# Hybrid decoder layer on eight cores: searches 1 to 3 placed one group of expert rows later

## The chip, the cores and the metric

The kernel runs on all 8 cores of one Trainium2 chip, every core with its own 64 of the 512 positions. The metric is the device time of the slowest core in microseconds (us). Engine names: PE is TensorE (PEld its weight loads), DVE VectorE, ACT ScalarE, POOL GpSimd, SP SyncE, which here only issues transfers.

## The reference, cut to what matters

An attention group and a short-convolution group make `h`; then comes the channel mixer (PEER), in which the change lies. For each position and each of 8 heads it scores 128 keys on two sides, takes the best 16 of each side, of their sums the best 16 again, and those 16 pairs name 16 of 16,384 experts. An expert is a row `u` and a row `v` of 1,024 numbers each.

```
q = jnp.einsum('bld,df->blf', x, w_query).reshape(B, L, PEER_HEADS, 2, D_KEY // 2)
s1 = jnp.einsum('blhd,nd->blhn', q[..., 0, :], keys1)
s2 = jnp.einsum('blhd,nd->blhn', q[..., 1, :], keys2)
v1, i1 = lax.top_k(s1, PEER_TOPK)
v2, i2 = lax.top_k(s2, PEER_TOPK)
best, flat = lax.top_k(cand, PEER_TOPK)          # cand: all sums v1 + v2
gate = jax.nn.softmax(best, axis=-1)
act = jax.nn.gelu(jnp.einsum('bthkd,btd->bthk', u[eb], xb))
out = jnp.einsum('bthk,bthkd->btd', gb * act, v[eb])
```

The last two lines are nearly all of the traffic: 8 heads x 16 experts for each position, fetched by index.

## The kernel before

**Stages.** Up to about 67 us a core computes the norm, the projections, attention, convolution and the output projection. Then comes the mixer, which takes the rest. Every engine has its instructions written out by hand, in its own order, and semaphores between them. An engine runs its list in order: what stands behind a waiting instruction waits too.

**Tiles of the mixer.** A core has 64 positions and 8 heads. Two heads are laid over 128 partitions (64 positions x 2), so there are 4 passes `p` (PAIRS) of 16 experts, and 64 "rows" in all. Row `i` is one indirect DMA: 128 experts, one for each partition, with `u` and `v` side by side, 8 KB each and 1 MB together. It lands in slot `i % 14` of the tile `ring` (SLOTS = 14, line 61). Rows are worked on in groups (GROUPS, line 73): groups 0 to 6 of 8 rows, then one of 4 and two of 2. Passes 0 to 3 give rows 0 to 15, 16 to 31, 32 to 47 and 48 to 63, that is two groups each.

**A search** (line 602, TensorE) of pass `p`: `query` multiplies hT with `wq` for both sides (32 matmuls; in the trace each is two records), `turn_query` transposes, `score_keys` (line 596) multiplies with the keys. ScalarE's part is `take_query(p)` (line 760): two copies into q_sb, two into qT. Both engines pass the work back and forth.

**A choice** `choose(p)` (line 1065, VectorE) waits for the scores of both sides (`keys_scored`, line 1070), finds the best of them and writes the indices of pass `p` into `expert` in two parts of 8, each with one step of `chosen`.

**A group** `n` then passes through: `dot_rows(n)` (line 1117, VectorE) takes the product of each landed row's `u` with the token, in a fused instruction at line 1122; `gelu_of(n)` (line 781, ScalarE); `weigh(n)` (line 1127, VectorE), one instruction; `diag_of(n)` (line 786, ScalarE), which makes one diagonal matrix for each row; `add_rows(n)` (line 637, TensorE), which multiplies the diagonals with the rows' `v`, two matmuls of 512 columns a row (four records), and counts `v_added` up after each row.

**The transfers** are issued by GpSimd (line 828): row `i` waits for its part of `chosen` (line 825) and, from row 14 on, for its slot: `v_added` of at least `i - 13` (line 827). So `add_rows(n)` frees the slots of rows `8n + 14` to `8n + 21`.

**The order of each list.** VectorE's, which the change leaves as it is:

```
for n in range(len(GROUPS)):
    dot_rows(n)
    weigh(n)
    if n < 3:
        choose(n + 1)
```

with choose(0) ahead of the loop and a few small instructions left out here. TensorE's list before: search 0, some matmuls for the token, the residual and the final gain, search 1, then adds 0, search 2, adds 1, search 3, adds 2 and the rest. ScalarE's: take_query(1) ahead of the loop, take_query(2) and take_query(3) behind diag_of(0) and diag_of(1). `gate_of(p)` (line 777), also ScalarE's, is the softmax's exponential of pass `p` and waits for the whole choice of `p`.

Of the kernel before, what the change touches and what calls it, by code (L numbers as in the profile page):

```python
# [92 lines left out]
def build_program(nc):  # L93
# [19 lines left out]
    with ctx:  # L113
# [109 lines left out]
        def bank(i, half):  # L223
            return Q[i][:, 512 * half:512 * half + 512]
# [117 lines left out]
        def _(pe):  # L342
# [3 lines left out]
            def mm(out, lhsT, rhs, start, stop):  # L346
                return nc.tensor.matmul(out, lhsT, rhs, start=start, stop=stop)  # L347
# [209 lines left out]
            def turn_stream(part):  # L557

                pe.wait_ge(h1_ready, part + 1)
                for j in range(2):  # L560
                    at = PART_D * part + 128 * j
                    last = nc.tensor.transpose(hT_bank[part][:, 128 * j:128 * (j + 1)], h1[:, at:at + 128], ident)  # L562
                last.then_inc(h1_turned, 1)
# [11 lines left out]
            def query(p, side, ks):  # L575
                pe.wait_ge(wq_loaded[p], 16)
                if p:
                    pe.wait_ge(queryT_ready[side], p)
                for n in ks:
                    k = turned_ks[n]  # L580
                    if p == 0:
                        pe.wait_ge(hT_ready, n // 4 + 1)
                    for hh in range(2):
                        at = 256 * hh + 128 * side
                        last = mm(bank(2, side)[64 * hh:64 * hh + 64, 0:128], hT[:, k, :], wq[p][:, k, at:at + 128], n == 0, n == KD - 1)
                if n == KD - 1:
                    last.then_inc(query_done, 1)
# [4 lines left out]
            def turn_query(p, side):  # L592
                pe.wait_ge(query_ready, 2 * p + side + 1)
                nc.tensor.transpose(turned_query(side), q_sb[:, side, :], ident).then_inc(query_turned, 1)  # L594

            def score_keys(p, side):
                pe.wait_ge(queryT_ready[side], p + 1)
                if p:
                    pe.wait_ge(scores_read, p)
                mm(key_bank[side][:, 0:128], qT[:, side, :], keys[:, side, :], True, True).then_inc(keys_scored, 1)  # L600

            def search(p):
                query(p, 0, range(0, KD // 2))
                if p == 0:
                    turn_stream(1)
                    query(p, 1, range(0, KD // 2))
                    pe.wait_ge(ss2_ready, 1)
                    mm(bank(3, 1)[:, 0:1], pair_sum, ss2[:, 0:1], True, True).then_inc(ss2_paired, 1)
                query(p, 0, range(KD // 2, KD))
                query(p, 1, range(KD // 2 if p == 0 else 0, KD))  # L610
                for side in range(2):
                    turn_query(p, side)
                pe.wait_ge(keys_gain_loaded, 32)
                for side in range(2):
                    score_keys(p, side)
# [17 lines left out]
            def keep_warm(cols):  # L633

                mm(bank(2, 1)[:, 0:cols], ident, final_gain[:, 0:cols], True, True)

            def add_rows(n):

                for i in range(*GROUPS[n]):
                    pe.wait_ge(diag_ready, i + 1)  # L640
                    if i < ROWS - TAIL:
                        pe.wait_ge(row_loaded[i % SLOTS], landed(i))
                    elif i < ROWS - 1:
                        pe.wait_ge(tail_loaded[i - ROWS + TAIL], 16)
                    for half in range(2):
                        a = 64 * half
                        at = D + HALF_D * half
                        if i == ROWS - 1:
                            pe.wait_ge(last_loaded[half], 16)
                        last = mm(bank(1, 0)[a:a + 64, :], w_diag[:, i % WSLOTS, :], ring[:, i % SLOTS, at:at + HALF_D], False, i == ROWS - 1)  # L650
                    last.then_inc(v_added, 1)

            search(1)
            for n in range(len(GROUPS)):
                add_rows(n)
                if n < 2:
                    search(n + 2)
                if n == len(GROUPS) - 2:
                    keep_warm(HALF_D)

# [4 lines left out]
        def _(sc):  # L665
            def act(to, src, f, **kw):
                return nc.scalar.activation(to, src, f, **kw)  # L667
# [92 lines left out]
            def take_query(p):  # L760

                for side in range(2):
                    n = 2 * p + side
                    sc.wait_ge(query_done, n + 1)
                    if n == 0:
                        sc.wait_ge(inv2_ready, 1)
                    if p:
                        sc.wait_ge(query_turned, n - 1)
                    act(q_sb[:, side, :], bank(2, side)[:, 0:128], ACT.Copy, scale=ss2[:, 2:3]).then_inc(query_ready, 1)
                for side in range(0 if p else 1, 2):  # L770
                    n = 2 * p + side
                    sc.wait_ge(query_turned, n + 1)
                    if p:
                        sc.wait_ge(keys_scored, n - 1)
                    act(qT[:, side, :], bank(2, side)[:, 128:256], ACT.Copy).then_inc(queryT_ready[side], 1)

            def gate_of(p):
                sc.wait_ge(chosen, PARTS * (p + 1))
                act(gate[:, p, :], best[:, p, :], ACT.Exp, bias=neg_best[:, p:p + 1], accum_out=gate_sum[:, p:p + 1]).then_inc(gate_exp, 1)

            def gelu_of(n):
                p, part = group_at(n)
                sc.wait_ge(part_dotted, n + 1)
                act(acts[:, p, part], dots[:, p, part], ACT.Gelu_apprx_tanh, scale=ss2[:, 2:3]).then_inc(gelu_ready, 1)

            def diag_of(n):

                sc.wait_ge(weight_ready, n + 1)
                for i in range(*GROUPS[n]):
                    p, j = row_at(i)  # L790
                    if i >= WSLOTS:
                        sc.wait_ge(v_added, i - WSLOTS + 1)
                    act(w_diag[:, i % WSLOTS, :], stacked_ident, ACT.Copy, scale=weight[:, p, j:j + 1]).then_inc(diag_ready, 1)
# [2 lines left out]
            sc.wait_ge(final_spread, 1)  # L796
            act(final_gain[:, :], bank(3, 0), ACT.Copy).then_inc(final_ready, 1)
            gate_of(0)
            take_query(1)
            for n in range(len(GROUPS)):  # L800
                gelu_of(n)
                diag_of(n)
                if n < 2:
                    take_query(n + 2)
                if n < 3:
                    gate_of(n + 1)

            bring_table(ACT.Sqrt)
# [422 lines left out]
```

## Time and profile before

| | |
|---|---|
| median of 3 runs | 293.29 us (293.23 to 293.8) |
| the profiled execution, its own time | 293.99 us |
| its span on core 1, the slowest | 292.2 us |
| spans of the 8 cores | 289.6 to 292.2 us |
| PE / DVE / ACT / POOL busy | 178.5 / 154.1 / 67.6 / 63.8 us |
| DMA | 92.22 MB, mean 316 GB/s |
| of it expert rows (queue q0) | 67.11 MB, 68.0% of the span on 16 engines |
| mean granted TensorE clock, core 1 | 0.761 |

The span runs from the first to the last instruction of the core; the profiled execution's own time has what lies around it as well. Busy shares are means over stages with different limits, so the mixer is read by its timelines: there a row has the start, the duration, the operation with its tiles and, in brackets, the idle time before it and what ended that.

### The profile page before, as it was taken

To read this page: it belongs to the slowest core of one execution; us is meant where nothing else is said; L and a number is where in the kernel's file an instruction comes from. 1 tells how busy PE (TensorE), PEld (TensorE's weight loads), DVE (VectorE), ACT (ScalarE), POOL (GpSimd) and SP (SyncE) were. 2 spreads that over 40 slices of the span, in tenths; PEclk is the share of its full clock that TensorE was granted. 3 is DMA by queue.
4 is the path that set the end of the run, shared out by engine and by line. 5 is a ranking of instruction groups with operands and counts; after the bars stand their busy time and mean duration, and the time that the engine had idled before them with its cause. 6 is when DMAs were issued, how large, how long until landed. Compare 5 with 4: busy or idle time off the path is not lost.

```text
span 292.2 us, 2953 instructions; the slowest of 8 cores (289.6 to 292.2 us)
## 1 busy us (share of the span) xinstructions
PE 178.5 (61%) x994; PEld 85.2 (29%) x994; DVE 154.1 (53%) x465; ACT 67.6 (23%) x174; POOL 63.8 (22%) x73
## 2 busy tenths in 40 slices
PE   7999999999932207952982760292085038009684
PEld 3785545657620102530261210120021012002121
DVE  3546656352844338946974894533433443353451
ACT  2336236312300203043005520200030030003114
POOL 0000000000476002700540270064027007204100
PEclk9999999999975555885687585566558559755889
DMA  6999999999999999999999999999999999999960
GB/s 132 303 302 308 335 330 317 333 327 325 320 334 330 326 345 321 329 342 334 340 331 334 336 339 330 339 343 341 330 332 331 335 338 340 334 338 336 325 223 38
DMA packets 15811, 92.22 MB, mean 316 GB/s; under 512 B 2098, under 2 KB 3378, under 8 KB 7092
## 3 DMA queue, kind: packets, MB, share of 16 engines
q0 software_dynamic: 9520, 67.11, 68.0%
q1 hardware_dynamic: 6276, 24.92, 27.1%
q8 instruction: 8, 0.13, 0.2%
q14 instruction: 7, 0.06, 0.1%
HBM read 91.77 MB, written 0.26 MB: 315 GB/s over the span
## 4 chain that ended last, share of the span: by engine, by line
DMA 51%; PE 34%; DVE 5%; ACT 3%; POOL 3%; issue 2%; DVEq 0%
DMA ring<-experts,expert 51%; PE Q L347 32%; DVE ring L1122 3%; POOL ring L828 3%; ACT w_diag L667 1%; PE Q L486 1%; ACT acts L667 1%; DVE weight L1130 1%; PE Q L411 0%; DVE topi L1050 0%; PE Q L562 0%; ACT junk L667 0%; ACT L667 0%; PE Q L460 0%; PE Q L439 0%
## 5 line engine op out<-in xcount | busy, mean ns | idle before, releaser
L347 PE MATMUL Q<-ring,w_diag 128*64 128x512 f32 x256 | 79.5, 788 | 91.9 <-ACT w_diag L667 91.9
L1122 DVE CUSTOM_DVE_ANT_0 ring<-ring,Q 128x1024 f32<-128x1024 f32 x64 | 77.2, 1220 | 89.0 <-DMA ring<-experts,expert 84.8
L828 POOL DMA_INDIRECT ring<-experts,expert x62 | 58.5, 943 | 190.7 <-PE Q L347 105.6
L347 PEld LDWEIGHTS Q<-ring,w_diag 128*64 128x64 f32 x256 | 22.3, 179 | 146.6 <-ACT w_diag L667 111.9
L347 PE MATMUL Q<-wq,hT 128*64 128x128 f32 x256 | 21.3, 295 | 11.9 <-issue 11.9
L667 ACT ACTIVATE acts<-dots,ss 128x8 f32<-128x8 f32 (+2 forms) x10 | 3.0, 299 | 106.7 <-DVEq L1125 106.7
L667 ACT ACTIVATE w_diag<-small_t,weight 128x64 f32<-128x64 f32 x64 | 17.9, 338 | 18.8 <-PE Q L347 15.6
L347 PEld LDWEIGHTS Q<-wq,hT 128*64 128x64 f32 x256 | 16.9, 147 | 16.5 <-issue 16.5
L347 PE MATMUL Q<-w_conv,x 128*32 128x512 f32 (+1 forms) x96 | 16.6, 600 | 0.0
L667 ACT ACT_TABLE_LOAD x12 | 15.4, 1283 | 0.9 <-PEq L1226 0.7
L347 PE MATMUL Q<-w_first_t,x 128*128 128x160 f32 (+2 forms) x96 | 14.1, 324 | 0.0
L347 PEld LDWEIGHTS Q<-w_first_t,x 128*128 128x128 f32 (+1 forms) x96 | 10.9, 171 | 3.6 <-issue 2.7
L667 ACT ACTIVATE q_sb<-Q,ss 128x128 f32<-128x128 f32 x8 | 2.9, 367 | 38.4 <-remote 30.3
L881 DVE TENSOR_SCALAR x<-x,small_t 128x528 f32<-128x528 f32 x8 | 4.0, 495 | 8.2 <-ACT sq L667 8.2
L667 ACT ACTIVATE sq<-x 128x528 f32<-128x528 f32 x8 | 5.1, 643 | 11.1 <-DMA x<-x_cols 8.7
L347 PE MATMUL Q<-junk 128*128 128x512 f32 x8 | 5.9, 911 | 1.5 <-DVE junk L863 1.5
L347 PEld LDWEIGHTS Q<-w_conv,x 128*32 128x32 f32 (+1 forms) x96 | 4.9, 118 | 6.0 <-issue 3.7
L838 POOL DMA_INDIRECT ring<-experts,half_row x3 | 2.8, 936 | 16.3 <-PE Q L347 16.1
L1122 DVE DVE_READ_ACCUMULATOR2_ANT dots<- 128x1 f32 x64 | 5.3, 83 | 0.0
L594 PE MATMUL Q<-small_t,q_sb 128*128 128x128 f32 x8 | 2.9, 365 | 3.4 <-issue 1.8
L667 ACT ACTIVATE probs<-shifted,row_neg 128x528 f32<-128x528 f32 x4 | 2.9, 735 | 7.6 <-DVE row_neg L959 7.6
L347 PE MATMUL Q<-cT,q_lat 128*128 128x264 f32 x16 | 4.4, 399 | 0.0
(200 smaller groups left out, 180.6 us busy)
## 6 DMA issues: line engine op xcount, KB each, us to landing
wq<-w_query SPq DMA_DIRECT2D x4, 2048.0 KB, 24.0
w_conv<-w_conv SPq DMA_DIRECT2D x12, 512.0 KB, 16.1
x<-x_cols SPq DMA_DIRECT2D x8, 264.0 KB, 7.5
w_out_conv<-w_out SPq DMA_DIRECT2D x1, 2048.0 KB, 24.3
w_out_att<-w_out SPq DMA_DIRECT2D x1, 2048.0 KB, 28.5
w_first_t<-w_first SPq DMA_DIRECT2D x8, 208.0 KB, 7.6
ring<-experts,expert POOLq DMA_INDIRECT x62
w_uq_t<-w_uq SPq DMA_DIRECT2D x1, 768.0 KB, 11.7
```

Source lines behind the costliest of these rows:

```text
L347: return nc.tensor.matmul(out, lhsT, rhs, start=start, stop=stop)
L486: nc.tensor.transpose(bank(2, 0)[:, 128 * t:128 * (t + 1)], probs[:, i % 2, 128 * t:128 * (t + 1)], ident)
L594: nc.tensor.transpose(turned_query(side), q_sb[:, side, :], ident).then_inc(query_turned, 1)
L667: return nc.scalar.activation(to, src, f, **kw)
L828: nc.gpsimd.indirect_dma_start(ring[:, n % SLOTS, :], None, experts_d, bass.IndirectOffsetOnAxis(ap=expert[:, p, j:j + 1], axis=0)).then_i ...
L838: nc.gpsimd.indirect_dma_start(ring[:, n % SLOTS, D * h:D * (h + 1)], None, halves_d, bass.IndirectOffsetOnAxis(ap=half_row[:, h, i:i + 1] ...
L881: V.tensor_scalar(x[:, k, 0:L], x[:, k, 0:L], vec(V_G1, k), None, ALU.mult).then_inc(x_ready, 1)
L1122: V.tensor_tensor_reduce(out=ring[:, i % SLOTS, 0:D], in0=ring[:, i % SLOTS, 0:D], in1=Q[0][:, :], scale=1.0, scalar=0.0, op0=ALU.mult, op ...
L1130: V.scalar_tensor_tensor(weight[:, p, part], acts[:, p, part], gate_inv[:, p:p + 1], gate[:, p, part], ALU.mult, ALU.mult).then_inc(weight ...
```

## The change

It moves three calls of `search` on TensorE and the three calls of `take_query` that answer to them on ScalarE, each behind one more group: search 1 from ahead of adds 0 to behind them, search 2 from behind adds 0 to behind adds 1, search 3 from behind adds 1 to behind adds 2. Nothing is added or removed, and the lists of VectorE, GpSimd and SyncE stay as they are.

```
--- before.py
+++ after.py
@@ -650,11 +650,10 @@
                         last = mm(bank(1, 0)[a:a + 64, :], w_diag[:, i % WSLOTS, :], ring[:, i % SLOTS, at:at + HALF_D], False, i == ROWS - 1)
                     last.then_inc(v_added, 1)
 
-            search(1)
             for n in range(len(GROUPS)):
                 add_rows(n)
-                if n < 2:
-                    search(n + 2)
+                if n < 3:
+                    search(n + 1)
                 if n == len(GROUPS) - 2:
                     keep_warm(HALF_D)
 
@@ -796,13 +795,11 @@
             sc.wait_ge(final_spread, 1)
             act(final_gain[:, :], bank(3, 0), ACT.Copy).then_inc(final_ready, 1)
             gate_of(0)
-            take_query(1)
             for n in range(len(GROUPS)):
                 gelu_of(n)
                 diag_of(n)
-                if n < 2:
-                    take_query(n + 2)
                 if n < 3:
+                    take_query(n + 1)
                     gate_of(n + 1)
 
             bring_table(ACT.Sqrt)
```

TensorE's list, from the matmuls of the final gain on: `Q<-wq,hT` are the products of a search, `Q<-small_t,q_sb` its transposes, `Q<-keys_t,qT` its scores, and `Q<-ring,w_diag` the adds, two for each row.

```order
@@ -86,4 +86,5 @@
 L347 MATMUL Q<-h,small_t 64x512 x2
 L347 MATMUL Q<-gain_halves 128x512
+L347 MATMUL Q<-ring,w_diag 64x512 x16
 L347 MATMUL Q<-wq,hT 64x128 x32
 L594 MATMUL Q<-small_t,q_sb 128x128 x2
@@ -97,5 +98,5 @@
 L594 MATMUL Q<-small_t,q_sb 128x128 x2
 L347 MATMUL Q<-keys_t,qT 128x128 x2
-L347 MATMUL Q<-ring,w_diag 64x512 x92
+L347 MATMUL Q<-ring,w_diag 64x512 x76
 L347 MATMUL Q<-final_gain_rows,small_t 128x512
 L347 MATMUL Q<-ring,w_diag 64x512 x4
```

The 8 rows' adds of group 0 now stand ahead of search 1, and so of every search, and the adds behind search 3 are 38 rows' where they were 46.

ScalarE's list, from the copy of the final gain on: `q_sb<-Q` and `qT<-Q` are take_query's copies, `acts<-dots` gelu_of, `w_diag<-` diag_of. Before:

```order
L667 ACTIVATE final_gain_rows<-Q 128x512
L667 ACT_TABLE_LOAD
L667 ACTIVATE gate,gate_sum<-best,neg_best 128x16
L667 ACTIVATE q_sb<-Q,ss 128x128 x2
L667 ACTIVATE qT<-Q 128x128 x2
L667 ACT_TABLE_LOAD
L667 ACTIVATE acts<-dots,ss 128x8
L667 ACTIVATE w_diag<-small_t,weight 128x64 x8
```

And with the change:

```order
L666 ACTIVATE final_gain_rows<-Q 128x512
L666 ACT_TABLE_LOAD
L666 ACTIVATE gate,gate_sum<-best,neg_best 128x16
L666 ACT_TABLE_LOAD
L666 ACTIVATE acts<-dots,ss 128x8
L666 ACTIVATE w_diag<-small_t,weight 128x64 x8
L666 ACTIVATE q_sb<-Q,ss 128x128 x2
L666 ACTIVATE qT<-Q 128x128 x2
L666 ACT_TABLE_LOAD
```

take_query(1) has moved from ahead of group 0's gelu to behind its 8 diagonals; the table load of the gelu stands now right behind the gate of pass 0.

## Rows read from the trace of the kernel before

**Rows 1.** The page: DMA busy share in 40 slices; its chain that ended last.

```profile
DMA  6999999999999999999999999999999999999960
...
DMA 51%; PE 34%; DVE 5%; ACT 3%; POOL 3%; issue 2%; DVEq 0%
```

**Rows 2.** Timeline of VectorE at group 0's end: start us, us, operation, [idle before].

```profile
109.36 1.22 DVE L1122 CUSTOM_DVE_ANT_0 ring<-ring,Q 128x1024 f32<-128x1024 f32 x1 [1.90 <-DMA ring<-experts,expert]
...
111.09 0.23 DVE L1130 SCALAR_TENSOR_TENSOR weight<-acts,gate_inv,gate 128x8 f32<-128x8 f32 x1 [0.20 <-ACT acts L667]
111.23 0.29 DVE L1049 MAX8 topv<-Q 128x8 f32<-128x128 f32 x1
...
114.37 0.29 DVE L1058 TENSOR_REDUCE expert<-hit 128x8 uint32<-128x128 f32 x1
...
120.49 1.21 DVE L1122 CUSTOM_DVE_ANT_0 ring<-ring,Q 128x1024 f32<-128x1024 f32 x1
...
123.91 1.22 DVE L1122 CUSTOM_DVE_ANT_0 ring<-ring,Q 128x1024 f32<-128x1024 f32 x1
```

**Rows 3.** Timeline of VectorE at the ends of groups 1 and 2.

```profile
134.89 1.22 DVE L1122 CUSTOM_DVE_ANT_0 ring<-ring,Q 128x1024 f32<-128x1024 f32 x1 [1.79 <-DMA ring<-experts,expert]
...
136.55 0.23 DVE L1130 SCALAR_TENSOR_TENSOR weight<-acts,gate_inv,gate 128x8 f32<-128x8 f32 x1 [0.42 <-ACT acts L667]
136.69 0.29 DVE L1049 MAX8 topv<-Q 128x8 f32<-128x128 f32 x1
...
146.09 1.21 DVE L1122 CUSTOM_DVE_ANT_0 ring<-ring,Q 128x1024 f32<-128x1024 f32 x1
...
161.97 0.29 DVE L1049 MAX8 topv<-Q 128x8 f32<-128x128 f32 x1
...
171.80 1.21 DVE L1122 CUSTOM_DVE_ANT_0 ring<-ring,Q 128x1024 f32<-128x1024 f32 x1
```

**Rows 4.** Timeline of TensorE: adds of groups 0 and 1, searches 2 and 3.

```profile
111.75 9.96 PE L347 MATMUL Q<-ring,w_diag 128*64 128x512 f32 x32 [12.33 <-ACT w_diag L667]
121.53 2.80 PE L347 MATMUL Q<-wq,hT 128*64 128x128 f32 x38
...
128.61 1.04 PE L347 MATMUL Q<-keys_t,qT 128*128 128x128 f32 x4
137.21 10.67 PE L347 MATMUL Q<-ring,w_diag 128*64 128x512 f32 x32 [7.56 <-ACT w_diag L667]
147.70 2.80 PE L347 MATMUL Q<-wq,hT 128*64 128x128 f32 x38
...
154.65 1.04 PE L347 MATMUL Q<-keys_t,qT 128*128 128x128 f32 x4
```

**Rows 5.** Timeline of GpSimd: the issue of row 14.

```profile
114.01 0.94 POOL L828 DMA_INDIRECT ring<-experts,expert  x1 [20.43 <-PE Q L347]
```

**Rows 6.** Timeline of VectorE: the dots of rows 38 and 39.

```profile
207.50 1.22 DVE L1122 CUSTOM_DVE_ANT_0 ring<-ring,Q 128x1024 f32<-128x1024 f32 x1 [1.92 <-DMA ring<-experts,expert]
...
210.60 1.22 DVE L1122 CUSTOM_DVE_ANT_0 ring<-ring,Q 128x1024 f32<-128x1024 f32 x1 [1.87 <-DMA ring<-experts,expert]
```

**Rows 7.** Transfers by tile: KB each, median us to landing.

```profile
y<-y_sb SPq DMA_DIRECT2D x1, 256.0 KB, 2.0
...
small_t<-small SPq DMA_DIRECT2D x1, 21.5 KB, 2.7
```

**Rows 8.** Timelines of GpSimd and VectorE: row 0's issue and its dot.

```profile
75.70 1.09 POOL L828 DMA_INDIRECT ring<-experts,expert  x1 [74.44 <-DVE expert L1075]
...
87.61 1.22 DVE L1122 CUSTOM_DVE_ANT_0 ring<-ring,Q 128x1024 f32<-128x1024 f32 x1 [4.04 <-DMA ring<-experts,expert]
```

**Rows 9.** Timeline of TensorE: search 1.

```profile
78.22 3.16 PE L347 MATMUL Q<-wq,hT 128*64 128x128 f32 x53
...
94.19 0.37 PE L347 MATMUL Q<-wq,hT 128*64 128x128 f32 x1 [1.83 <-issue]
...
98.06 1.36 PE L347 MATMUL Q<-keys_t,qT 128*128 128x128 f32 x4
```

More of the change, by code:

```diff
@@ L651, in add_rows @@
                     last.then_inc(v_added, 1)
-            search(1)
             for n in range(len(GROUPS)):
                 add_rows(n)
-                if n < 2:
-                    search(n + 2)
+                if n < 3:
+                    search(n + 1)
                 if n == len(GROUPS) - 2:
@@ L798, in _ @@
             gate_of(0)
-            take_query(1)
             for n in range(len(GROUPS)):
@@ L802, in _ @@
                 diag_of(n)
-                if n < 2:
-                    take_query(n + 2)
                 if n < 3:
+                    take_query(n + 1)
                     gate_of(n + 1)
```

## The prediction

> **What bounds the kernel now.** I read the page first. Its DMA row is at 9 tenths from the second slice to the last but two, and its chain puts 51% of the span to the DMA of expert rows [rows 1]. So from about 85 us on the kernel lasts as long as 64 rows of 1 MB take, if the queue never runs dry. The cadence: the dots of rows 15 and 39, each begun when its row landed, stand at 134.89 and 210.60 [rows 3, 6], which is 24 rows in 75.7 us, 3.155 us a row or 25.2 us a group.
>
> The timelines tell what fills the queue. Row 14 can be issued when group 0's first row has been added: the issue stands at 114.01 [rows 5], 2.26 us behind the start of the adds at 111.75 [rows 4]. When group n is weighed, its 8 rows still hold their slots and the other 6 of the ring hold rows on their way. Those 6 last 6 x 3.155 = 18.9 us. What matters is therefore how late each group is weighed; a delay beyond what those 6 cover leaves the DMA empty.
>
> VectorE's list is weigh(n), choose(n + 1), dots(n + 1), weigh(n + 1). Before, a choice begins right behind the weighing (111.09 and 111.23, 136.55 and 136.69) [rows 2, 3], since its search was finished earlier; the next search runs behind the adds (adds at 111.75, search 2 at 121.53, its scores at 128.61) [rows 4] while VectorE chooses for the pass before it.
>
> **The change, part by part.** With the change, choose(n + 1) needs search n + 1, and that stands on TensorE behind adds(n), which need weigh(n). What lay side by side becomes one chain: weigh, adds, search, choice, dots, weigh. The dots stand behind the choice, although rows have landed. Each link has a row of before:
>
> 1. Weighing to the start of the adds: 111.09 to 111.75 and 136.55 to 137.21 [rows 2 to 4], 0.66 us.
> 2. Start of the adds to both scores: 4 score records take 1.04 us, and the first side's are done halfway, 0.52 us in. That is 128.61 + 0.52 - 111.75 = 17.4 us, and 154.65 + 0.52 - 137.21 = 18.0 us [rows 4]. I take 17.7. ScalarE's copies lie inside it.
> 3. The choice: 111.23 to 120.49 and 136.69 to 146.09 [rows 2, 3], so 9.3 us. The third has a few index instructions behind it, 161.97 to 171.80 [rows 3], 9.8 us.
> 4. Dots of 8 landed rows: 120.49 to 123.91 are three intervals of 1.14 us [rows 2]. Seven of them, and from the last dot's start to the weighing 1.7 us (134.89 to 136.55, 109.36 to 111.09) [rows 2, 3]: 9.7 us.
>
> A turn is 0.66 + 17.7 + 9.3 + 9.7 = 37.4 us where the DMA needs 25.2. There are three such turns. Weighings come at 111.1, 148.5, 185.9 and, with the third choice 0.5 longer, at 223.8.
>
> Now the queue. A row issued into an empty queue has no row before, so I bound it. At least it takes the issue (0.94) [rows 5] and its own 3.155: 4.1 us. At most what row 0 took, beside the weights of later searches, from its issue at 75.70 to its dot at 87.61 [rows 8]: 11.9 us. Between them I add 2.0 us to the lower end, the time of the 256 KB store; a 21.5 KB load took 2.7 [rows 7]. So 6.1 us from issue to landing, nearest to the rows of lone transfers.
>
> - Row 16 needs an index of choose(1), written 3.4 us into the choice (111.23 to 114.37 + 0.29) [rows 2]. The choice begins at 111.1 + 0.66 + 17.4 = 129.1, the index is there at 132.5, the row lands at 138.6; by cadence from row 15 it would at 138.0. A pause of 0.6 us.
> - Row 22 needs a slot of adds(1): issue at 148.5 + 0.66 + 2.26 = 151.4, landing 157.5, just what the cadence gives. No pause. The ring's depth swallows the first turn.
> - Row 29 lands at 179.6. Row 30 needs adds(2): issue at 185.9 + 2.92 = 188.8, landing 194.9 in place of 182.7. Pause 12.2 us.
> - Row 37 lands at 217.0. Row 38 needs adds(3): issue 223.8 + 2.92 = 226.7, landing 232.8 in place of 220.1. Pause 12.7 us.
>
> Behind that no choice is left. Rows 32 to 37 are dotted by 223.8 + 6 x 1.14 = 230.6, before row 38 lands, and row 46 is issued near 241, ahead of row 45's landing near 255; from there all goes by cadence as before. Row 38's dot stood at 207.50 [rows 6]; 232.8 - 207.5 = **25.3 us later**, about the sum of the pauses (25.5).
>
> What I cost at nothing: ScalarE's table loads and gate(n + 1), which run beside the dots; the index work of the choices' second halves, since POOL waits for slots by then; the place that search 1 leaves at 78 to 99 us, because TensorE waited 12.33 us for diagonals behind it [rows 4], so adds(0) start no sooner; the end of the kernel, which stands behind the last row as before.
>
> The sum: 293.99 + 25.3 = 319.3 us against the profiled execution. The median of the runs shown is 0.7 lower, 293.29, so I forecast **318.6 us**.
>
> The lone row of 6.1 us can be held against the Trainium skill. "DMA: Bandwidth & Descriptors", section "Anatomy of one DMA — SWDGE (gpsimd) path", puts a DMA at about 2.0 us fixed plus its bytes at 436 GB/s, an estimate of 4.4 us for 1 MB. By it, with the 0.94 of the issue, the row would land 0.8 us sooner and the total would be 317.8. No row of before shows a lone expert row.
>
> **The rivals.**
>
> A. *A search runs thinly.* Search 1 took 78.22 to 98.06, 19.8 us, to its scores, against 7.1 for search 2 (121.53 to 128.61); single records stand 1.8 us apart with idle time put to "issue" [rows 4, 9]. In the new place each search is on the path, so one such search costs 19.8 - 7.1 = 12.7 us more: 331 us, and all three 357. Against it: searches 2 and 3 stood behind adds, as all three do now, and both took 7 us; and TensorE idles longer ahead of the adds than it did. 12%.
>
> The Trainium skill bears on this: "Runtime: NRT & Kernel Launch", section "Instruction fetch mechanics", says that a sequencer fetches its instructions ahead and that the fetch is mostly hidden. By that rule alone no search would be thin and A has no chance. Search 1's row does not fit it well if its idle time is fetching, which no row shows.
>
> B. *The turns are shorter.* At search 1's first pace (53 records in 3.16 us) [rows 9] against 38 in 2.80 [rows 4], 64 records save 0.9 us; the 7.1 leave 2.4 beyond the records, of which gaps may be 1.6. So 2.5 us a turn, 7.5 in all: 311 us. TensorE would have to come back from a longer idle faster than it did. 7%.
>
> C. *No slower.* The ring covers it: the 6 rows under way and the lead of the issue over the landing. Three turns of 37.4 and the 0.5 exceed three of 25.2 by 37.1 us, and 25.3 of that come through, so 11.8 us are covered. Nothing would come through at an excess of about 3.8 us a turn, that is with scores 9.3 us after the adds begin in place of 17.7, before the adds themselves are over (9.96 and 10.67 us) [rows 4]. The point where it decides is `keys_scored` on VectorE. It holds only if the adds gave TensorE away in between, which an engine's fixed order excludes, or if the change did not do what it says, and its list of instructions shows that it does. Time 293.3. 3%, with less than 1% for faster, where the 20 us that search 1 leaves free would have to speed up rows 0 to 7, which land at the DMA's cadence already (87.61 to 109.36 is 7 x 3.11) [rows 2, 8].
>
> **How the numbers follow.** The forecast has 78%. Its own range: a lone row between 4.1 and 11.9 us shifts only the last landing, by -2.0 to +5.8, as the earlier pauses move with it; the choice among 17.4 and 18.0 in link 2 moves 3 x 0.3. With half of B below: 313 to 325. To hold the time 8 times in 10 I go to 312 below and to 328 above, part of the way to one thin search. A measurement here can tell 0.2% (0.6 us) from no change. Slower by over 0.2%: forecast, A and B, 97%. Within 0.2%: 2%. Faster: 1%.
>
> **What would show it.** In the changed kernel's trace: weighings near 148, 186 and 224; VectorE idle ahead of the MAX8 of choices 1 to 3, released by TensorE, some 18 us each; GpSimd's issues of rows 30 and 38 near 189 and 227; the DMA row falling in two stretches, near 178 to 190 and 215 to 228, and hardly at 135; from row 38 on the old cadence. The steps are wrong if the scores come much later or sooner than 17.7 us behind the start of the adds, if a third long pause appears near 135 to 155, if the pauses are not near 12 us, or if row cadence after a pause is other than 3.155. The whole is wrong if the choices begin without waiting.

## The result and the profile after

| | before | changed |
|---|---|---|
| median | 293.55 us (293.23 to 294.38, 4 runs) | 316.80 us (316.55 to 317.77, 4 runs) |
| ratio, with its 95% interval | | 1.0773 (1.0738 to 1.0807) |
| profiled execution, its own time | 293.99 us | 316.97 us |
| its slowest core and span | core 1, 292.2 us | core 5, 315.2 us |
| mean DMA rate over the span | 316 GB/s | 293 GB/s |

The change costs 23.3 us, 7.7%; the forecast was 25.3 and 318.6 us. In some executions of any of these kernels the cores of one die are longer than the others at a lower granted clock; the times of the experiments below are taken from the others, and leave out such runs (among them 300.9 and 302.4 us of the kernel with only the scores late, 322.7 and 325.4 of the changed one with 12 slots). The page of the changed kernel has, in 40 slices of 7.88 us, the granted TensorE clock, the DMA's busy share and its rate, and below them the chain that ended last. The lines answer to [rows 1].

```profile
PEclk9999999999655569655965569555769756756978
DMA  7999999999999999999999349990599999999991
GB/s 150 282 324 298 333 334 315 344 322 337 314 344 337 332 339 334 347 306 331 335 333 330 121 141 248 328 333 17 174 299 334 337 332 342 325 334 343 332 307 40
...
PE 42%; DMA 26%; DVE 21%; issue 4%; POOL 3%; ACT 3%; DVEq 0%
```

The DMA row now has two holes, in slices 23 and 24 (173 to 189 us) and in 28 and 29 (213 to 228 us). Nothing else in the span shows one, and none stands near 135 us. The DMA's share of the chain fell from 51% to 26%; PE's rose from 34 to 42% and DVE's from 5 to 21%. That is the chain of adds, search, choice and dots that the prediction put together.

VectorE's timeline on core 5 (start us, us, operation, [idle before <- releaser]) shows the turns. The MAX8 rows are the beginnings of choices 1 to 3, L1127 the weighings of groups 1 to 3, the last two rows the dots of rows 38 and 39. They answer to [rows 2, 3, 6]; the weighing of group 0 stood at 109.92.

```profile
124.54 0.30 DVE L1046 MAX8 topv<-Q 128x8 f32<-128x128 f32 x1 [14.39 <-PE Q L347]
...
143.37 0.23 DVE L1127 SCALAR_TENSOR_TENSOR weight<-acts,gate_inv,gate 128x8 f32<-128x8 f32 x1 [0.43 <-ACT acts L666]
162.19 0.30 DVE L1046 MAX8 topv<-Q 128x8 f32<-128x128 f32 x1 [18.60 <-PE Q L347]
...
181.09 0.23 DVE L1127 SCALAR_TENSOR_TENSOR weight<-acts,gate_inv,gate 128x8 f32<-128x8 f32 x1 [0.20 <-ACT acts L666]
...
199.63 0.30 DVE L1046 MAX8 topv<-Q 128x8 f32<-128x128 f32 x1 [18.32 <-PE Q L347]
...
218.96 0.23 DVE L1127 SCALAR_TENSOR_TENSOR weight<-acts,gate_inv,gate 128x8 f32<-128x8 f32 x1 [0.43 <-ACT acts L666]
...
228.60 1.22 DVE L1119 CUSTOM_DVE_ANT_0 ring<-ring,Q 128x1024 f32<-128x1024 f32 x1 [2.57 <-DMA ring<-experts,expert]
...
232.77 1.22 DVE L1119 CUSTOM_DVE_ANT_0 ring<-ring,Q 128x1024 f32<-128x1024 f32 x1 [2.94 <-DMA ring<-experts,expert]
```

A choice that began 0.14 us behind a weighing before now waits 14.39, 18.60 and 18.32 us for TensorE. Turns, that is from weighing to weighing, are 33.5, 37.7 and 37.9 us (109.92, 143.37, 181.09, 218.96). Row 38 is dotted at 228.60, 21.1 us later than before. TensorE on the same core, in rows that answer to [rows 4]: adds 0, search 1 and its scores, adds 1, search 2 and its scores.

```profile
110.59 9.28 PE L347 MATMUL Q<-ring,w_diag 128*64 128x512 f32 x32 [32.70 <-ACT w_diag L666]
119.70 3.66 PE L347 MATMUL Q<-wq,hT 128*64 128x128 f32 x64
...
124.05 0.97 PE L347 MATMUL Q<-keys_t,qT 128*128 128x128 f32 x4
...
144.03 9.63 PE L347 MATMUL Q<-ring,w_diag 128*64 128x512 f32 x32 [19.01 <-ACT w_diag L666]
153.49 2.91 PE L347 MATMUL Q<-wq,hT 128*64 128x128 f32 x45
156.71 0.27 PE L347 MATMUL Q<-wq,hT 128*64 128x128 f32 x1 [0.32 <-issue]
...
159.00 1.57 PE L347 MATMUL Q<-wq,hT 128*64 128x128 f32 x14 [0.54 <-issue]
...
161.39 1.27 PE L347 MATMUL Q<-keys_t,qT 128*128 128x128 f32 x4
```

Search 1 runs its 64 records in 3.66 us without a gap, and its scores begin 13.5 us behind the start of the adds. Search 2 runs 45 records, then small pieces with idle time put to "issue" between them, and its scores begin 17.4 us behind; I call such pieces a thin stretch. Search 3 does as search 2.

GpSimd's issues on core 5, which answer to [rows 5]: row 29's, and then rows 30 and 38, each after 27 us of waiting for adds:

```profile
156.18 0.94 POOL L825 DMA_INDIRECT ring<-experts,expert  x1 [0.27 <-issue]
184.01 0.94 POOL L825 DMA_INDIRECT ring<-experts,expert  x1 [26.89 <-PE Q L347]
...
221.88 0.94 POOL L825 DMA_INDIRECT ring<-experts,expert  x1 [27.12 <-PE Q L347]
```

The windows of core 5 (stretch, its length, busy time and count of PE, PEld, DVE, ACT and POOL, then granted clock, DMA share, GB/s) show the holes:

```profile
175.00:180.00 5.00, 0.00 (x0) 0.00 (x0) 5.00 (x9) 0.00 (x0) 0.00 (x0) 0.50 0.17 67
180.00:185.00 5.00, 3.25 (x8) 1.01 (x10) 0.97 (x4) 2.19 (x8) 0.94 (x1) 0.50 0.00 0
185.00:190.00 5.00, 5.00 (x22) 1.60 (x20) 0.00 (x0) 0.35 (x1) 2.81 (x3) 0.83 0.83 272
190.00:195.00 5.00, 4.34 (x54) 2.83 (x49) 0.00 (x0) 0.00 (x0) 3.75 (x4) 1.00 0.99 228
...
210.00:215.00 5.00, 0.00 (x0) 0.00 (x0) 5.00 (x9) 0.62 (x1) 0.00 (x0) 0.50 0.54 200
215.00:220.00 5.00, 0.38 (x2) 0.29 (x4) 4.57 (x10) 1.08 (x5) 0.00 (x0) 0.50 0.00 0
220.00:225.00 5.00, 5.00 (x16) 1.35 (x14) 5.00 (x11) 1.47 (x6) 1.87 (x2) 0.57 0.17 54
```

DMA idle adds up to 5 x (0.83 + 1.00 + 0.17) = 10.0 us in the first and 5 x (0.46 + 1.00 + 0.83) = 11.5 us in the second. The cores differ more than before. Core 1 was the slowest before, with 292.2 us. Now it loses 11.7 us and has the shortest span; its turns are 32.6, 33.5 and 34.2 us. Cores 0 to 3 have spans of 303.9 to 309.1, cores 4 to 7 of 312.5 to 315.2, and these four have the thin stretches in searches 2 and 3.

### The profile page after: what moved, and what is told of

Read it like the earlier page. It is cut to its first block, busy times and chain, and to the rows that moved or that the text cites. A ratio compares the mean times of both kernels' runs of the same rounds, so it can differ in the third digit from the quotient of the medians.

```text
span 315.2 us, 2953 instructions; the slowest of 8 cores (303.9 to 315.2 us)
## 1 busy us (share of the span) xinstructions
PE 169.8 (54%) x994; PEld 82.3 (26%) x994; DVE 152.5 (48%) x465; ACT 67.8 (21%) x174; POOL 63.9 (20%) x73
## 4 chain that ended last, share of the span: by engine, by line
PE 42%; DMA 26%; DVE 21%; issue 4%; POOL 3%; ACT 3%; DVEq 0%
PE Q L347 40%; DMA ring<-experts,expert 26%; DVE ring L1119 10%; POOL ring L825 3%; DVE topi L1047 2%; DVE topv L1046 1%; DVE hit L1052 1%; DVE hit L1053 1%; ACT w_diag L666 1%; DVE expert L1055 1%; DVE flat L1047 1%; PE Q L486 1%; ACT acts L666 1%; DVE best L1046 1%; DVE weight L1127 1%
## 5 line engine op out<-in xcount | busy, mean ns | idle before, releaser
L347 PE MATMUL Q<-ring,w_diag 128*64 128x512 f32 x256 | 73.7, 737 | 135.0 <-ACT w_diag L666 135.0
L1119 DVE CUSTOM_DVE_ANT_0 ring<-ring,Q 128x1024 f32<-128x1024 f32 x64 | 76.0, 1219 | 62.7 <-DMA ring<-experts,expert 62.7
L347 PEld LDWEIGHTS Q<-ring,w_diag 128*64 128x64 f32 x256 | 21.1, 169 | 185.5 <-ACT w_diag L666 154.7
L1046 DVE MAX8 topv<-Q 128x8 f32<-128x128 f32 x8 | 2.3, 289 | 52.0 <-PE Q L347 52.0
L666 ACT ACTIVATE w_diag<-small_t,weight 128x64 f32<-128x64 f32 x64 | 17.9, 338 | 18.4 <-PE Q L347 15.2
L347 PE MATMUL Q<-wq,hT 128*64 128x128 f32 x256 | 18.6, 284 | 3.2 <-issue 3.2
L347 PEld LDWEIGHTS Q<-wq,hT 128*64 128x64 f32 x256 | 15.0, 140 | 7.8 <-issue 7.8
L666 ACT ACTIVATE gate<-best,neg_best 128x16 f32<-128x16 f32 x4 | 1.2, 308 | 28.2 <-DVE expert L1055 28.2
L347 PE MATMUL Q<-keys_t,qT 128*128 128x128 f32 x16 | 4.4, 396 | 0.0
```

The source lines that it names most:

```text
L1046: chain(V.max(vals, values))
L1119: V.tensor_tensor_reduce(out=ring[:, i % SLOTS, 0:D], in0=ring[:, i % SLOTS, 0:D], in1=Q[0][:, :], scale=1.0, scalar=0.0, op0=ALU.mult, op ...
```

## The experiments

Every number is the median on one chip, beside the kernel before on the same chip; where only two runs count, both stand. That gave 292.3 us for the first four kernels, 292.4 for the next four, 290.2 for three more and 293.7 for the last. Differences are therefore taken to the kernel before of the same chip.

| kernel | us | us more than before, same chip |
|---|---|---|
| only search 1 late | 292.2 | none (ratio 1.0002, 0.9969 to 1.0035) |
| searches 1 and 2 late | 304.4 | 12.1 (1.0405, 1.0316 to 1.0494) |
| only the scores late | 295.6 and 296.8 | 3.3 and 4.5 |
| changed, 12 slots | 319.1 and 321.6 | 26.8 and 29.3 |
| only search 3 late | 294.7 | 2.3 (1.0067, 1.0041 to 1.0093) |
| before, 12 slots | 292.5 | none (1.0012, 0.9989 to 1.0034) |
| dots before the choice | 308.2 | 15.9 (1.0581, 1.0507 to 1.0656) |
| changed, kept warm | 314.9 | 22.5 (1.0757, 1.0726 to 1.0787) |
| changed, warm to the adds | 311.3 | 21.1 (1.0752, 1.0688 to 1.0817) |
| changed, issues held | 309.5 | 19.3 (1.0656, 1.0608 to 1.0704) |
| changed, again | 314.2 | 24.0 |
| warm and held | 305.2 | 11.5 (1.0387, 1.0344 to 1.0429) |

### Which searches are late: one, two, or the last

Only search 1 late. TensorE's list (ScalarE's take_query calls likewise), against the changed kernel:

```
                 add_rows(n)
-                if n < 3:
-                    search(n + 1)
+                if n == 0:
+                    search(1)
+                if n < 2:
+                    search(n + 2)
```

> Only search 1 stands behind adds 0; search 2 follows it directly, search 3 is at its old place. Theory (one long turn, covered by the ring): weighing of group 1 near 143 in place of 135 us, but row 22 is issued near 146 and lands by cadence, choice 2 does not wait, no DMA pause: 293.6 us, at most 294.5. Rival (each late search costs its share whatever the ring holds, a third of 23.2): 301.3 us.

Measured: 292.2 against 292.3 us, ratio 1.0002. Group 1 is weighed 33.2 us behind group 0 on core 0 and no time is lost. This one late search is free.

Searches 1 and 2 late, search 3 directly behind search 2:

```
-                if n < 3:
-                    search(n + 1)
+                if n < 2:
+                    search(n + 1)
+                if n == 1:
+                    search(3)
```

> Searches 1 and 2 late as in the change, search 3 directly behind search 2. Theory: two long turns, weighings near 110, 143, 181; one DMA pause of about 9 us before row 30, none before row 38, and one more us for the refill: 304 us (302 to 306). Rival (equal shares): 309.1 us.

Measured: 304.4 against 292.3 us, 12.1 more, inside the expected 302 to 306 and 1.6 us over the 10.5 of its middle; equal shares would be 15.5. On core 0 group 2 is weighed at 180.2 and group 3 at 199.7, a turn of 19.5 us, since choice 3 does not wait and the rows are there.

Only search 3 late, against the kernel before:

```
-                if n < 2:
-                    search(n + 2)
+                if n in (0, 2):
+                    search(2 + n // 2)
```

> Searches 1 and 2 at their old places, search 3 behind adds 2. Theory (cover first, and the cover is about one turn): choice 3 begins near 177 to 181 in place of 161, weighing of group 3 near 198 to 202 in place of 187, row 38 issued near 201 to 205 and landed 0 to 4 us later than before: 0 to 4 us more than the kernel before on the same chip. Rival (a third of the loss for each search): 7.7 us more.

Measured: 2.3 us more (ratio 1.0067), in the expected 0 to 4 and far from 7.7. So a single late search, the first or the last, costs nothing or 2 us, two cost 12 and three 23: the ring covers one long turn, the rest come through. Search 2 late by itself was not run.

### The length of the chain

The queries and transposes stay at their old places; only the two score matmuls stand behind the adds, against the kernel before:

```
+                if p == 0:
+                    score(0)
+
+            def score(p):
                 pe.wait_ge(keys_gain_loaded, 32)
...
                 add_rows(n)
+                if n < 3:
+                    score(n + 1)
                 if n < 2:
                     search(n + 2)
```

> Queries and transposes of searches 1 to 3 at their old places, only the score matmuls behind the adds. Theory (the length of the chain counts): from the start of the adds to the choice about 10 us in place of 14 to 18, a turn of 29.7, row 38 issued near 203 and landed near 210: 296.5 us (295 to 298.5). Rival (it counts that the choice waits for the adds, not for how long): near 316.8 us.

Measured: 295.63 and 296.75 us, 3.3 and 4.5 more than before, in the expected 295 to 298.5. VectorE on core 3, weighing of group 0 and start of choice 1:

```profile
111.29 0.23 DVE L1136 SCALAR_TENSOR_TENSOR weight<-acts,gate_inv,gate 128x8 f32<-128x8 f32 x1 [0.20 <-ACT acts L673]
121.86 0.30 DVE L1055 MAX8 topv<-Q 128x8 f32<-128x128 f32 x1 [10.34 <-PE Q L347]
```

The choice begins 9.9 us behind the start of the adds at 111.96. The wait for the adds is still there, three times, yet little is lost: it is the length that counts, not the order.

### The ring

The two kernels with a ring of 12 slots differ from the changed one and from the one before in one number:

```
-SLOTS = 14
+SLOTS = 12
```

> The changed kernel with a ring of 12 slots in place of 14. Theory (the rows under way cover the turns): two rows of 3.155 us less cover, all of it comes through: 323.1 us (322 to 325). Rival (the loss is not a DMA that runs dry but slower transfers or engines): no difference, 316.8 us.

> The kernel before with a ring of 12 slots. Theory: its row issues stand some 11 us ahead of need, and 2 slots take 6.3 us of that, so no difference to before (within 0.5 us). Rival (a shallower ring costs by itself, whatever the turns): the 6 us more that 12 slots cost the changed kernel.

Changed with 12 slots: 26.8 and 29.3 us more than before, where the changed kernel has 23.3 and 24.0 on two chips. At 319.1 and 321.6 us both are under the expected 322 to 325, and the difference of 2.8 to 6.0 us is too wide to tell one row from two. The traces tell it: behind the fourth weighing 28 rows are still to be fetched with 12 slots and 26 with 14, and from this weighing to the end of the span the eight cores took 100.2 to 102.2 us with 12, against 94.2 to 96.2 in the changed kernel and 93.8 to 95.4 in its other run. That is 5.5 and 6.2 us more in the mean, near the 6.3 of 2 rows of 3.155. The kernel before with 12 slots: ratio 1.0012, no difference. The slots pay for late weighings about one row for one, and only once the turns are long.

### The dots ahead of the choice

VectorE's list of the changed kernel with the choice between dots and weighing (the few index instructions behind the last choice move with it, left out here):

```
                 dot_rows(n)
+                if 1 <= n < 4:
+                    choose(n)
                 if n in (0, 2, 4, 6):
                     invert_gate(n // 2)
                 weigh(n)
-                if n < 3:
-                    choose(n + 1)
```

> The changed kernel, but VectorE does dots n before choice n (weighing n behind it), so the dots lie beside the adds and the search. Theory: the dots leave the chain; weighings near 148, 181 and 206, one pause before row 16 (near 8 us, its index comes late), a small one before row 38, which lands near 216: 302 us (299 to 306). Rival (the dots' place behind the choice plays no part, adds and search alone make the loss): 316 us.

Measured: 308.2 us, outside the expected range, though the dots' place does matter (15.9 us more than before instead of 23 to 24). Weighings 1 and 2 came at 144.8 and 181.1 on core 1, where 148 and 181 were expected; the third came at 211.2 in place of 206. VectorE on core 1:

```profile
181.14 0.23 DVE L1127 SCALAR_TENSOR_TENSOR weight<-acts,gate_inv,gate 128x8 f32<-128x8 f32 x1 [2.10 <-ACT acts L666]
...
194.30 1.22 DVE L1119 CUSTOM_DVE_ANT_0 ring<-ring,Q 128x1024 f32<-128x1024 f32 x1 [1.70 <-DMA ring<-experts,expert]
...
199.86 0.30 DVE L1046 MAX8 topv<-Q 128x8 f32<-128x128 f32 x1 [4.33 <-PE Q L347]
```

The dots were done 4.3 us before the scores of search 3 on this core; on cores 4 to 7, whose searches had no thin stretch, the third weighing came at 204.8 to 208.7, as expected. I had let the choice follow the dots and forgotten that search 3, 18 us behind its adds on this core, now ends last; besides, ScalarE's table load for the gelu of 1.3 us stands behind the gate, and so in the chain. The 15.9 us are also not the turns alone. Choice 1 now stands behind the dots of group 1, the index of row 16 comes late, and the expected pause of some 8 us ahead of row 16 is there: the page of core 1 has the DMA empty in the 18th of its 40 slices, 130 to 138 us.

```profile
DMA  6999999999999999806999997996699999999990
```

### The size of link 2: clock and thin stretches

Matmuls that nobody reads, ahead of adds 0 (26) and behind each search (15), in the changed kernel:

```
+            pe.wait_ge(final_ready, 1)
+            for _ in range(26):
+                keep_warm(HALF_D)
             for n in range(len(GROUPS)):
                 add_rows(n)
                 if n < 3:
                     search(n + 1)
+                    for _ in range(15):
+                        keep_warm(HALF_D)
```

> The changed kernel with matmuls that nobody reads ahead of adds 0 (26) and behind searches 1 to 3 (15 each), so that TensorE does not idle before the adds. Theory (the granted clock sets part of the turn): adds begin at full clock and take about 8 in place of 9.5 us, three turns shorter by 1.5 to 2 us each: 311.5 us (309 to 314). Rival (adds go by ScalarE's diagonals or by issue, not by the clock): 316.8 us. If the added matmuls run on into the adds, they cost instead.

Measured: 22.5 us more than before, against 23.3 and 24.0 of the changed kernel on other chips, and outside the expected 309 to 314 us. The run doesn't test the theory, as its premise was not met. TensorE on core 1, the added matmuls and adds 0, then two windows of it:

```profile
82.58 24.26 PE L347 MATMUL Q<-final_gain_rows,small_t 128*128 128x512 f32 x52 [0.69 <-ACT final_gain_rows L671]
111.18 9.81 PE L347 MATMUL Q<-ring,w_diag 128*64 128x512 f32 x32 [4.34 <-ACT w_diag L671]
```

```profile
100.00:110.00 10.00, 6.84 (x16) 2.67 (x15) 4.17 (x8) 0.00 (x0) 0.00 (x0) 0.99 0.99 342
...
112.00:114.00 2.00, 2.00 (x8) 0.67 (x6) 0.00 (x0) 0.67 (x3) 0.56 (x1) 0.50 1.07 365
```

The added matmuls end 4.3 us ahead of the adds, and the adds begin at a granted 0.50 and take 9.8 us, where they took 8.5 to 9.9 without them. With 29 and 21 in their place they reach up to adds 1 and 2:

> As the kernel kept warm, with 29 and 21 matmuls so that they reach up to the adds (in the run with 26 and 15 TensorE stood 4 to 6 us ahead of the adds and was granted 0.50 again as they began). Theory (the clock sets part of the turn): adds begin at 1.00 and take about 8 us in place of 9.7, three turns shorter by 1.5 to 2 us: 4 to 6 us under the changed kernel on the same chip. Rival (the adds go by ScalarE's diagonals or by issue): no difference to the changed kernel.

TensorE on core 1, added matmuls and adds 1:

```profile
122.65 18.19 PE L347 MATMUL Q<-final_gain_rows,small_t 128*128 128x512 f32 x42
141.81 7.09 PE L347 MATMUL Q<-ring,w_diag 128*64 128x512 f32 x32 [0.98 <-ACT w_diag L671]
```

```profile
142.00:144.00 2.00, 2.00 (x10) 0.58 (x10) 0.00 (x0) 1.49 (x6) 0.82 (x1) 1.00 0.93 307
```

Adds 1 run at a granted 1.00 and take 7.09 us in place of 9.2 to 9.9, and so do adds 2. Ahead of adds 0 TensorE still stood 3.3 to 6.0 us, and they took 8.7 to 10.1. Spans of cores 0 to 3 are 296.0 to 299.0 us, against 304.3 to 306.2 in the changed kernel run again on that chip, 6 to 10 us less. The median is only 2.9 us lower (311.3 against 314.2), less than the expected 4 to 6, because cores 4 to 7 kept their thin stretches and set the time.

For those, rows 25 to 29 and 33 to 37 of the changed kernel are held by GpSimd until the search is scored:

```
                 if n >= SLOTS:
                     pool.wait_ge(v_added, n - SLOTS + 1)
+                if n in (25, 33):
+                    pool.wait_ge(keys_scored, 6 if n == 25 else 8)
```

> The changed kernel, but GpSimd holds rows 25 to 29 until both sides of search 2 are scored and rows 33 to 37 until search 3 is. Theory (the thin stretches in searches 2 and 3 on one die, some 4 us each, come while GpSimd issues rows): no such stretch on any core, from the start of adds to the choice about 14 in place of 18 us, 7 to 8 us less on the slowest cores: 6 to 8 us under the changed kernel on the same chip. Rival (the thin stretches have another cause): same time as the changed kernel, up to 2 us more if the hold delays rows.

> The changed kernel unaltered, as the base for the two others of this call. Every theory: 22 to 25 us more than the kernel before.

Measured: 309.5 us against 314.2 of the changed kernel, 4.7 less; less than the expected 6 to 8. Core 7, the slowest of the changed kernel, gained 5.7 (312.3 to 306.6), and then the others are next, at up to 308.6. TensorE on core 7, searches 2 and 3:

```profile
152.67 3.66 PE L347 MATMUL Q<-wq,hT 128*64 128x128 f32 x64
...
186.68 3.66 PE L347 MATMUL Q<-wq,hT 128*64 128x128 f32 x64
```

Both take 3.66 us for 64 records without a gap, and so on all cores. The first kernel above says the same. On its core 0 searches 1 and 2 run back to back, and search 3 behind adds 1:

```profile
121.67 3.66 PE L347 MATMUL Q<-wq,hT 128*64 128x128 f32 x64
...
126.91 3.71 PE L347 MATMUL Q<-wq,hT 128*64 128x128 f32 x64
...
155.33 2.57 PE L347 MATMUL Q<-wq,hT 128*64 128x128 f32 x44
158.34 0.42 PE L347 MATMUL Q<-wq,hT 128*64 128x128 f32 x2 [0.44 <-issue]
...
160.46 1.40 PE L347 MATMUL Q<-wq,hT 128*64 128x128 f32 x15 [0.38 <-issue]
```

GpSimd on that core, last issue ahead of searches 1 and 2, the next one, and the last beside search 3:

```profile
116.80 0.94 POOL L830 DMA_INDIRECT ring<-experts,expert  x1 [0.77 <-PE Q L347]
130.20 0.94 POOL L830 DMA_INDIRECT ring<-experts,expert  x1 [12.47 <-DVE expert L1060]
...
158.22 0.94 POOL L830 DMA_INDIRECT ring<-experts,expert  x1 [0.30 <-issue]
```

128 records pass without a gap while GpSimd waits from 117.7 to 130.2; in search 3 the gaps, from 157.9 to 160.5, come beside its last issues and just behind them. They can trail the issues wholly: in the trace before, on core 1, the last issue ended at 124.2 and the gaps of search 2 stand at 124.3 to 126.1. That the issues bring them is shown by holding the issues, not by their coinciding. A late fetch of TensorE's instructions is not seen: in the window from 190 to 200 us of the changed kernel's core 5, which holds all of its thin search 3, the only queue that moves packets is that of the expert rows, and the instruction queues q8 and q14 move none (beside its search 2 q8 moved one block, at 159.0):

```profile
q0 software_dynamic: 362, 2.68, 99.6%
```

What in TensorE or ahead of it is held up stays open.

Both edits in one:

> Both edits in one: matmuls that nobody reads up to the adds, and GpSimd's rows 25 to 29 and 33 to 37 held until the search is scored. Theory (clock and thin stretches are two separate parts of the turn): all cores like the undisturbed die of the kernel kept warm to the adds, turns near 31.5 to 33 us, row 38 landing near 211 to 214: 9 to 12 us more than the kernel before on the same chip. Rival (the matmuls added bring the thin stretches back on one die, or the one gain takes in the other): as with one edit alone, 19 to 21 us more.

Measured: 305.2 against 293.7 us, 11.5 more, in the expected 9 to 12. Turns of 31.3 to 34.3 us on all cores, spans of 299.6 to 303.4. About half of the change's cost was clock and thin stretches; the other half is left when both are gone but for the clock of adds 0, and is the length of the chain.

## Why the prediction was right, and which term was off

**What bounds it.** Right. The queue runs dry twice, where the rows behind adds 2 and adds 3 are issued late, and from row 39 on the cadence holds. The runs with one, two and three late searches (0 to 2, 12 and 23 us), the one with only the scores late and those with 12 slots show both the chain and the cover. The changed kernel on a second chip gave 24.0 us more than the one before.

**Links 1, 3 and 4.** 110.59 - 109.92 = 0.67 us; choice 1 to its dots 124.54 to 133.73, 9.2 us; eight dots and the weighing 133.73 to 143.37, 9.6 us. All as priced.

**Link 2, the term that was mis-sized.** I took 17.7 us for all three turns, from two searches of one core. On core 5 it was 14.0, 18.2 and 17.9 us from the start of the adds to the choice, on cores 0 to 3 between 13.1 and 14.6 throughout. The 17.4 and 18.0 of the trace before held a thin stretch each, like the one in search 2 above: behind the 38 records of [rows 4] come two single ones and then the rest, 6.4 us in all for the first of them. On core 5 of the same trace search 2 had none, and its link 2 was 124.41 + 0.49 - 111.03 = 13.9 us. The first row is of core 1, the others of core 5:

```profile
126.10 1.81 PE L347 MATMUL Q<-wq,hT 128*64 128x128 f32 x24 [0.41 <-issue]
```

```profile
111.03 9.21 PE L347 MATMUL Q<-ring,w_diag 128*64 128x512 f32 x32 [24.15 <-ACT w_diag L667]
120.06 3.66 PE L347 MATMUL Q<-wq,hT 128*64 128x128 f32 x64
...
124.41 0.97 PE L347 MATMUL Q<-keys_t,qT 128*128 128x128 f32 x4
```

Search 1 got none in its new place, since GpSimd then waits for its indices and issues nothing. So the first turn was 33.5 us and not 37.4, and scores that come much sooner than 17.7 us were one of the signs that I had named for a wrong step. With 14.0 in all three turns my own sum gives 25.3 - 3 x 3.7 = 14.2 us, and on cores 0 to 3, which had no thin stretch now, row 38 was dotted 10.8 to 17.2 us later than before on the same core. So the sum holds on both dies, each with its own link 2. That the forecast of the time is within 2 us is partly luck: it needed thin stretches on the slowest core in two of the three turns, and I had priced them without knowing them as such.

**The lone row.** Taken at 6.1 us. Row 38 was issued at 221.88 and dotted at 228.60 when it landed, 6.7 us. Over the eight cores it took 5.5 to 6.9 us. The 4.4 us estimated from "DMA: Bandwidth & Descriptors" of the Trainium skill, section "Anatomy of one DMA — SWDGE (gpsimd) path", with the 0.94 of the issue, is 1.4 short of core 5's and 0.2 short of the shortest; the measurement decides.

**The sum.** Row 38 came at 228.6 and not at 232.8: 1.2 us because group 0 was weighed at 109.9 on this core and not at 111.1, 3.9 for the first turn, then 0.3 and 0.6 back for the second turn and the lone row. From there to the end I had counted nothing, but 1.9 us came on top (the span is 23.0 longer, row 38 21.1 later): row 39 stood 4.2 us behind row 38 where it had been 3.1, and the 22 rows from 39 to 61 took 0.8 us more. So what I had taken too long and what I had not counted cancelled in part. That sum is made from core 1 to core 5; core to core the loss runs from 11.7 us on core 1 to 23.8 on core 5.

**The pauses.** No pause before rows 16 and 22, as said, but 10.0 and 11.5 us of idle DMA for the two others where 12.2 and 12.7 stood (as lateness of a landing, which is not quite the same measure). The first is shorter since adds 2 began at 181.75 and not at 186.6, though not by all of these 4.8 us, as the rows ahead had landed earlier too. In the second, the rows behind the first hole came slower than the cadence (228 GB/s in 190 to 195 us) and filled part of it; that is my reading of the windows, and no run tests it.

**The rivals.** A, a thin search at 12.7 us, did not come; thin stretches that lengthened link 2 by 2 to 4 us did, in two searches on four cores, and their like was in my price. "Runtime: NRT & Kernel Launch" of the Trainium skill, section "Instruction fetch mechanics", has the fetch mostly hidden; the trace fits that as far as it goes, with no instruction packet in the 10 us around a thin search, and what the runs show is that the thin stretches go away when GpSimd holds its issues. B, shorter turns, was right for the first turn on every core and for all three on cores 0 to 3; of the 3.7 us that link 2 was shorter in the first turn of core 5, 2.7 are the search's records, which take 3.7 us without a thin stretch and took 6.4 with it. Since the slowest core counts, that gave 1.8 us off the forecast and not 7.5. C is out: choices waited on every core.

**Left open.** Why cores 4 to 7 in this run, and cores 0 to 3 in the trace before and in other runs, have the thin stretches and the other die has none, in kernels where GpSimd issues at the same place on both. No run separates that.

## What to carry to other kernels

When an engine's work is moved behind something it waits for, write the cycle down, link by link, with what stands behind it in each engine's list, and hold it against the pace of the bounding resource; buffers under way pay for a fixed number of late cycles, the first ones, and then every microsecond comes through. A prefetch ring hides one late search of three at a cost of 0 to 2 us, so a test with one is no evidence for three. Price a link from several cores: here the same search was 14 or 18 us, and the slowest core sets the time.

## What the runs showed of the hardware

- Matmuls of a search come thinly on one die, and not on the other, beside or just behind GpSimd's issues of indirect DMAs: 64 records take 3.66 us without issues beside them and 7.1 with them (153.49 to 160.57 on core 5, the last part at a lower clock), and holding the issues removes it.
- Behind a gap of 4.3 us on TensorE the adds began at a granted 0.50 (1.2 of 2.4 GHz) and took 9.8 us in all; behind a gap of 0.98 us they ran at 1.00 and took 7.09 us.
- Behind the first hole the DMA of core 5 moved 228 GB/s at a busy share of 0.99 in 190 to 195 us, against some 335 GB/s in steady flow. It is no rule: core 1 moved 375 GB/s in 185 to 190 us, as long behind its own hole.
